# A decoder step on eight cores: the sample's pooled differences behind the first tile, row columns earlier, down products in another bank, and 144 unread matmuls

## The edit

The sample's window sums and head gains (GpSimd) and its pooled differences (VectorE) move behind the work of tile 0; the row columns and row spread of tile t+1 move ahead of the u projection of tile t+2, and VectorE's copy of the columns with them; the sample's down products go to bank 6 instead of bank 0 and drop a wait for the sample's states; 120 matmuls of the identity by itself into bank 7, which nothing reads, run ahead of the first transposes, 12 more between the sample's gate matmuls and the transposes of tile 0, and 12 ahead of the sample's k projection.

```diff
             te.wait_ge(S('pset'), PSET['ident_bf'])
+            def unread(count):
+                for _ in range(count):
+                    te.matmul(PS[7][:, 0:128], lhsT=ident_bf[:], rhs=ident_bf[:])
+            unread(120)
             xn_tr('xn', SAMP, 80)
             te.wait_ge(S('pset'), PSET['wgb'])
             gates(SAMP)
+            unread(12)
             xn_tr('xn', 0, 128)
+            unread(12)
             fm('k', SAMP)
...
                 if t in LATE_TR:
                     xn_tr('xn', n, 128)
                     numerators(t)
+                    row_columns(t + 1)
+                    row_spread(t + 1)
                     gates(n)
                 else:
...
                     numerators(t)
+                    if t + 1 < EARLY:
+                        row_columns(t + 1)
+                        row_spread(t + 1)
                 if n < NT:
                     fm('u', n)
...
                 if t + 1 < EARLY:
-                    row_columns(t + 1)
-                    row_spread(t + 1)
                     fm('q', n)
...
             def sample_down(n):
...
-                te.wait_ge(S('cs_drained'), 15)
...
-                        ins = te.matmul(PS[0][:, c * 64:(c + 1) * 64], lhsT=wdn[f // 4][:, f % 4, c * 128:(c + 1) * 128],
+                        ins = te.matmul(PS[6][:, c * 64:(c + 1) * 64], lhsT=wdn[f // 4][:, f % 4, c * 128:(c + 1) * 128],
...
             xnt(2)
-            ve.wait_ge(S('us_sums'), 1)
-            U4, Ua4, Ub4 = [b[:].rearrange("p (g j) i -> p g j i", j=16) for b in (Us, Usa, Usb)]
-            for g, src in enumerate((Ua4[:, 0], Ub4[:, 0], Ua4[:, 2], Ub4[:, 2])):
-                samp(stt(Zs[:, g, :].rearrange("p (j t) -> p j t", t=4), src[:, :, 15:19], 1.0 / WIN[g], U4[:, g, :, 15:19],
-                         ALU.mult, ALU.subtract), 'zs%d' % g)
...
                 den(t)
+                if t + 1 < EARLY:
+                    columns(t + 1)
...
-                if t + 1 < EARLY:
-                    columns(t + 1)
                 cf(t)
...
                 out_add(t, 1)
+                if t == 0:
+                    ve.wait_ge(S('us_sums'), 1)
+                    U4, Ua4, Ub4 = [b[:].rearrange("p (g j) i -> p g j i", j=16) for b in (Us, Usa, Usb)]
+                    for g, src in enumerate((Ua4[:, 0], Ub4[:, 0], Ua4[:, 2], Ub4[:, 2])):
+                        samp(stt(Zs[:, g, :].rearrange("p (j t) -> p j t", t=4), src[:, :, 15:19], 1.0 / WIN[g], U4[:, g, :, 15:19],
+                                 ALU.mult, ALU.subtract), 'zs%d' % g)
...
             queries(0)
             up_block(1)
-            ge.wait_ge(S('us_copy'), 1)
-            ge.wait_ge(S('spool_in'), 16)
...
             ge.wait_ge(S('hgB_in'), 16)
             head_gains(0, 1)
             head_gains(1, 2)
-            head_gains(SAMP, 3)
...
                     queries(t + 1)
+                if t == 0:
+                    ge.wait_ge(S('us_copy'), 1)
+                    ge.wait_ge(S('spool_in'), 16)
+                    ge.tensor_copy(out=Us[:, :, 15:19], in_=uSs[:].rearrange("p (a t) -> p a t", t=4)).then_inc(S('us_ready'), 1)
+                    ge.wait_ge(S('us_ready'), 1)
+                    tt(Usa[:, :, 1:19], Us[:, :, 1:19], Us[:, :, 0:18], ALU.add).then_inc(S('ss'), 1)
...
+                    tt(Usb[:, 32:48, 15:19], Usa[:, 48:64, 15:19], Usa[:, 48:64, 7:11], ALU.add)._wait_ge(S('ss'), 3).then_inc(S('us_sums'), 1)
+                    head_gains(SAMP, 3)
                 if t + 2 < NT:
                     head_gains(t + 2, t + 4)
```

More of the change, by code:

```diff
@@ L1458, in dve_program @@
                     ve.wait_ge(S('sd_filled'), 1)
-                    ve.tensor_copy(out=sdT[:].rearrange("p c t -> p (c t)"), in_=PS[0][:]).then_inc(S('sd_copied'), 1)
+                    ve.tensor_copy(out=sdT[:].rearrange("p c t -> p (c t)"), in_=PS[6][:]).then_inc(S('sd_copied'), 1)
                 if n >= 2 and half == 0:
@@ L1627, in pool_program @@
                     queries(t + 1)
+                if t == 0:
[4 more added lines that the diff above has]
+                    tt(Usa[:, :, 1:19], Us[:, :, 1:19], Us[:, :, 0:18], ALU.add).then_inc(S('ss'), 1)
+                    tt(Usb[:, :, 3:19], Usa[:, 16:64, 3:19], Usa[:, 16:64, 1:17], ALU.add)._wait_ge(S('ss'), 1).then_inc(S('ss'), 1)
+                    tt(Usa[:, 32:64, 7:19], Usb[:, 16:48, 7:19], Usb[:, 16:48, 3:15], ALU.add)._wait_ge(S('ss'), 2).then_inc(S('ss'), 1)
+                    tt(Usb[:, 32:48, 15:19], Usa[:, 48:64, 15:19], Usa[:, 48:64, 7:11], ALU.add)._wait_ge(S('ss'), 3).then_inc(S('us_sums'), 1)
+                    head_gains(SAMP, 3)
                 if t + 2 < NT:
```

## What the kernel has to compute

```python
def block(x, pool_ctx, pos, run_mlstm, norm1, w_in, b_gate, w_pool, pool_scale, head_gain, w_out,
          norm2, w_up, w_down):
    u, q, k, v, o, ig, lf = mixer_inputs(x, norm1, w_in, b_gate)    # rmsnorm, one projection 1024 -> 2568
    u_ext = jnp.concatenate([pool_ctx.astype(u.dtype), u], axis=1)
    pool_out = pool_mix(u_ext, pos, w_pool, pool_scale)             # (window sum / count - u) @ w_pool, windows 2, 4, 8, 16
    h, mstate = run_mlstm(q, k, v, ig, lf)                          # gated matrix memory, chunk by chunk
    x = x + mixer_output(pool_out, h, o, head_gain, w_out, x.dtype)
    x = x + channel_mixer(x, norm2, w_up, w_down)                   # relu(x w_up)^2 w_down, 1024 -> 4096 -> 1024
    return x, u_ext[:, -POOL_CTX:], mstate
```

## Where the time went without the edit

| | |
|---|---|
| median of three runs | 828.89 us |
| profiled execution, its own time | 825.5 us |
| its span (slowest core; all cores 819.3 to 824.4) | 824.4 us |
| TensorE matmuls busy | 760.3 us, 92% |
| VectorE / ScalarE / GpSimd busy | 401.8 / 358.7 / 175.5 us |
| TensorE busy, 50 to 60 us / granted clock | 7.28 us / 1.00 |
| 60 to 70 us | 4.43 us / 0.56 |
| 70 to 80 us | 10.00 us / 0.59 |
| 140 to 400 us | 251.00 us / 1.00 |
| 600 to 824 us | 213.83 us / 0.98 |

### One profiled run, no edit

One profiled execution on the slowest core, in us unless ns is written; L12 is line 12 of the kernel. 1 busy time (PEld: TensorE's weight loads), 2 busy tenths in 40 slices (PEclk: granted clock), 3 DMA queues, 4 the chain that ended last, 5 costly groups with the idle time before them and its releaser, 6 DMA issues.

```text
span 824.4 us, 19377 instructions; the slowest of 8 cores (819.3 to 824.4 us)
## 1 busy us (share of the span) xinstructions
PE 760.3 (92%) x6859; PEld 531.5 (64%) x6859; DVE 401.8 (49%) x902; ACT 358.7 (44%) x885; POOL 175.5 (21%) x228
## 2 busy tenths in 40 slices
PE   2878779999999999999999999989999999989997
PEld 2657657877877877877877777878444444464443
DVE  1555653666666766755756845633114233222212
ACT  4263665567567567567567565333001010101102
POOL 4063433133132132132131242121101010000000
PEclk9996999999999999999999999999999999989999
DMA  9998699332332332432312239989535757353411
GB/s 161 169 208 129 121 185 157 92 109 61 92 102 63 96 86 74 102 83 73 92 62 74 75 77 153 189 158 184 179 103 180 249 189 238 128 206 115 157 74 51
DMA packets 65693, 104.99 MB, mean 127 GB/s; under 512 B 23216, under 2 KB 38512, under 8 KB 63808
## 3 DMA queue, kind: packets, MB, share of 16 engines
q1 hardware_dynamic: 51344, 77.06, 29.9%
q0 software_dynamic: 13824, 26.35, 22.2%
q10 hardware_dynamic: 432, 0.35, 0.1%
HBM read 93.38 MB, written 36.70 MB: 158 GB/s over the span
## 4 chain that ended last, share of the span: by engine, by line
PE 84%; issue 5%; DVE 4%; ACT 3%; DMA 2%; POOL 1%; DVEq 0%; ACTq 0%; POOLq 0%
PE B L696 27%; PE B L374 25%; PE B L347 10%; PE B L500 7%; PE B L358 6%; DMA wk<-w_in 2%; PE B L328 1%; PE B L669 1%; PE B L381 1%; PE B L336 1%; PE B L414 1%; DVE xnT L1042 1%; ACT Dt L710 1%; PE B L660 0%; PE B L440 0%
## 5 line engine op out<-in xcount | busy, mean ns | idle before, releaser
L374 PE MATMUL B<-xn2T,wup 128*128 128x256 bf16 x2048 | 240.2, 274 | 6.4 <-ACT rr L710 3.1
L696 PE MATMUL B<-wdn,aTl 128*128 128x512 bf16 x1024 | 222.7, 379 | 0.0
L374 PEld LDWEIGHTS B<-xn2T,wup 128*128 128x128 bf16 x2048 | 197.2, 98 | 36.3 <-issue 9.9
L696 PEld LDWEIGHTS B<-wdn,aTl 128*128 128x128 bf16 x1024 | 99.5, 98 | 119.3
L1042 DVE TENSOR_TENSOR ast<-rr 128x512 bf16<-128x512 f32 x116 | 96.7, 838 | 118.1 <-ACT rr L710 109.6
L1042 DVE TENSOR_TENSOR xt<-xt,B 128x512 f32<-128x512 f32 (+1 forms) x68 | 46.6, 687 | 173.9 <-PE B L696 139.0
L710 ACT ACTIVATE rr<-B 128x512 f32<-128x512 f32 x132 | 78.2, 595 | 120.6 <-PE B L374 109.8
L710 ACT ACTIVATE junk<-xt 128x1024 bf16<-128x1024 f32 (+2 forms) x18 | 18.2, 1009 | 215.4 <-DVE xt L1042 215.4
L500 PE MATMUL B<-w_out_sb,mixT 128*128 128x512 bf16 (+1 forms) x272 | 61.6, 379 | 5.8 <-issue 2.8
L1497 POOL TENSOR_SCALAR_AFFINE_SELECT Dt<-Dt 128x512 f32<-128x512 f32 x16 | 10.5, 655 | 229.6 <-ACT Dt L710 209.9
L500 PEld LDWEIGHTS B<-w_out_sb,mixT 128*128 128x128 bf16 (+1 forms) x272 | 25.5, 98 | 40.5 <-issue 12.6
(11 more groups left out here) (232 smaller groups left out, 929.0 us busy)
## 6 DMA issues: line engine op xcount, KB each, us to landing
aTd<-ast SPq DMA_DIRECT2D x56, 256.0 KB, 2.7
aTl<-aTd SPq DMA_DIRECT2D x14, 1024.0 KB, 7.0
xt<-xp SPq DMA_DIRECT2D x16, 512.0 KB, 4.7
wup<-w_up POOLq DMA_DIRECT2D x8, 1024.0 KB, 21.4
wdn<-w_down POOLq DMA_DIRECT2D x32, 256.0 KB, 9.2
yp<-xt SPq DMA_DIRECT2D x15, 512.0 KB, 6.2
x2d<-xt SPq DMA_DIRECT2D x14, 512.0 KB, 2.9
xt<-x2d SPq DMA_DIRECT2D x14, 512.0 KB, 8.3
```

The source lines that it names most:

```text
L374: ins = te.matmul(b[:, hf * 256:(hf + 1) * 256], lhsT=wup[f // 4][:, k, (f % 4) * 128:(f % 4 + 1) * 128], rhs=xn2T[g % 2][:, k, :], start= ...
L696: ins = te.matmul(b[0:rows_, :], lhsT=av[:, f, 0:rows_], rhs=wdn[f // 4][:, f % 4, half * 512:(half + 1) * 512], start=f == 0, stop=f == 31)
```

## Measured

New time over old: 0.993, so faster.

The changed kernel took 823.49 us, the median of seven runs (818.41 to 827.99), against 829.37 us of seven runs of the kernel before on the same chip: ratio 0.993 (95% interval 0.9901 to 0.9959). It is about 6 us faster where 16 were forecast. Ratios here compare undisturbed runs alone, on both sides.

The account below looks back on a forecast made before the run. A chain through other engines was taken to bind TensorE around the first tile, mostly TensorE itself behind it. 9.5 - 1.5 + 3 + 4.5 + 0.5 = 16 us off 828.9 gave 813 us, 8 in 10 between 806 and 821.

Parts of the forecast that it names:

- first mechanism: Tile 0: sums and Zs moved behind its work let Pt start near 57 us, where TensorE waited 8.29 us until 65.57.
- Tile 0: First tile: Pt starts sooner, softplus moves up about 5.99 us; with clock kept and row columns sooner, ends about 9.5 us earlier.
- The differences ahead of tile 1: Ahead of tile 1's Pt: the four Zs operations come back there, 0.23 to 1.29 us each, about 1.5 us lost.
- Row columns earlier: Tiles 1 and 2: columns ahead of the u projection end most of tile 2's 2.1 us colL wait, perhaps 1 us in tile 1.
- The sample's down products: At the sample's down products: they lose their 4.5 us wait for C0f, counted as 4.5 us gained.
- The unread products: At the start: run while TensorE waits; if the clock rises during the 120, the first projections gain about 0.5 us.
- The stages behind pass it on: Behind the changed places: stages with TensorE over 95% busy pass the whole 16 us on to the end.

## Review

### Why the predicted gain came out too high

The forecast was a gain of 16 us, and the kernel gained 6. It was right in direction and in its first mechanism. The main cause of the measured gain is the one part that the prediction put first: with only the sample's sums and differences moved behind tile 0, the kernel came to 0.9927 of the time before (0.9898 to 0.9956), and the whole change to 0.993 (0.9901 to 0.9959). Of the 10 us that are missing, 2 belong to this part (9.5 - 1.5 = 8 forecast, 6 measured, with 8 still inside the interval). The other 8 are the three other parts, forecast at 3 + 4.5 + 0.5 us: together they add nothing that these intervals show. Term by term:

- **Tile 0, forecast at 9.5 us.** The mechanism was right: TensorE's wait for Pt fell from 8.3 to 0.8 us, and ScalarE's softplus, which the prediction moved up by 6 us, starts 4.4 us after the tile's first score matmul instead of 10.4. The rest of the 9.5, about 3.5 us, was to come from the clock and the row columns, and that size was read from one core. The page of the profile shows the slowest core, and that one was slow partly because its granted clock stayed low (0.59 in 70 to 80 us). Two of the eight cores took 30.1 us for tile 0; the others took 26.7 to 27.3, and the median went from 26.9 to 21.2 us, 5.8 us less. For a core like the profiled one 9 us would have been right (30.1 less 21.2). The kernel before, core 0 and core 5 (us, busy time by engine, PEclk, DMA share, GB/s):

```profile
core 0: us, PE busy (x) PEld busy (x) DVE busy (x) ACT busy (x) POOL busy (x), PEclk, DMA share, GB/s
60.00:70.00 10.00, 4.63 (x49) 4.56 (x50) 7.93 (x16) 3.29 (x14) 7.04 (x9) 0.66 1.06 185
70.00:80.00 10.00, 9.46 (x100) 6.62 (x100) 6.69 (x22) 5.31 (x17) 1.77 (x2) 1.00 0.87 131
...
core 5: us, PE busy (x) PEld busy (x) DVE busy (x) ACT busy (x) POOL busy (x), PEclk, DMA share, GB/s
60.00:70.00 10.00, 4.43 (x42) 4.46 (x43) 7.57 (x15) 3.18 (x13) 7.34 (x10) 0.56 1.06 182
70.00:80.00 10.00, 10.00 (x89) 9.11 (x87) 5.04 (x18) 4.37 (x13) 1.77 (x2) 0.59 0.92 138
```

  The clock before was back at 1.00 on core 0 by 70 us, while core 5 stayed at 0.50, the lower level, for most of the next 8 us. The two cores with 30.1 us were also the slowest two of the eight (824.4 and 823.3 us), which may be why, with the sums alone moved, the slowest core gained 6 us by the ratio and the median core 4.1; one profiled execution of each kernel doesn't settle it.
- **The differences ahead of tile 1, forecast at a loss of 1.5 us.** Tile 1 grew by 0.5 us. The four operations took 0.54 us on VectorE, with GpSimd idle beside nearly all of that, where three of the four had taken 1.29 us each with GpSimd at work. TensorE's wait for tile 1's Pt grew by 0.2 us, so how much of the 0.5 is theirs isn't shown.
- **Row columns earlier, forecast at a gain of 3 us.** Nothing. The step that failed counted the wait for colL, VectorE's copy of the columns, as if nothing else stood behind it. That wait went, but on six of the eight cores the same up product then waited 2.0 us for ScalarE, which reads the spread rows out of the same bank to compute Dt, and on the other two the q projection of that tile waited 2.7 to 2.8 us for ScalarE to empty the u bank. TensorE's idle time over the first three tiles is the same, 12.8 us with the columns early and 12.7 with them put back. With them put back the ratio to the kernel before was 0.9923, with them moved 0.993.
- **The sample's down products, forecast at 4.5 us.** The wait did go, 4.5 us on every core. But behind it the products run out of instructions after 176 of 256: the stop is 1.3 to 4.0 us long, and 3.9 on the slowest core, where the 80 products behind it also took 4.45 us at a granted clock of 0.50. The step that failed took the products behind the wait to run on freely. The packet with the next instructions starts only as a 1 MB load, issued as the products begin, lands (within 1.2 us of it on every core). Before, the load had been issued 4.9 us ahead of the first product, the first products ran at the lower clock, and seven of the eight cores had no stop. With the load held back, and what is issued behind it, the stop went on seven of the eight cores, and the whole kernel came to 0.9871 of the time before; with this part of the change alone the ratio was 0.9987, and 0.9904 with the load held back as well. So the wait had cost more than its 4.5 us: behind it the products took 10.27 us on the profiled core, with the granted clock at 0.50 for the first 6 us of them, and without wait and stop they took 7.57.
- **The unread products, forecast at 0.5 us.** Nothing: on six cores the clock that they raised at about 5 to 8 us fell again at 15 to 18, near the first projections, and on the profiled core eight gate matmuls took 1.05 us as before. On the two cores where it stayed up the scores of tile 0 came at 56.4 and 56.8 us, no earlier than the median before, 56.2. Without the unread products the ratio was 0.9913 (0.9882 to 0.9944).
- **"The stages behind pass it on."** This held: tiles 3 to 14 took 369.5 us before and 369.6 after, and with the sums alone the gain at the scores of tile 3 (143.4 to 139.1 us) was still 4.1 us at the end of the span (821.4 to 817.3, medians).

On the median core the stages of the kernel, from its start to its end, changed by 1.0 - 5.8 + 0.5 + 1.2 + 0.1 + 0.7 - 4.5 + 0.6 - 0.1 = -6.3 us; the medians of the spans differ by 5.7 us.

### What to carry to other kernels

The page of an eight-core kernel shows its slowest core, so its waits hold that core's bad luck too: take each stage from several cores before it goes into a sum. When a wait is taken away, ask what ran under its cover and what the engine will wait for next; here it was the fetch of TensorE's own instructions, and in the third tile ScalarE, which held the same up product for 2.0 us. Ask too what the wait did to the clock: the products behind the 4.5 us wait ran at 0.50. A dense run of small matmuls uses instructions quickly, and a large load started at the same moment can starve it: with that load held back by about 8 us, until they were done, the ratio went from 0.993 to 0.9871, about as much again as the change had gained.

### What the runs showed of the hardware

- TensorE's instructions come in 16 KB packets over the same DMA engines as the data, and the runs show how many make one: taking 288 instructions (144 products with their weight loads) away from the program ahead moved the stop by 32 instructions, from product 176 to 192, and the count of these packets fell by one, from 59 to 58, so that 288 less 32 = 256 make one packet. The Trainium skill's page Runtime: NRT & Kernel Launch, section Instruction fetch mechanics, states the same blocks, "16 KiB blocks (256 instructions)", and the trace agrees. The section also says that crossing a block is mostly hidden; here a crossing cost 1.3 to 4.0 us where a 1 MB load stood in the way.
- 256 sample products take 7.57 us without a stop at a granted clock of 1.00, 30 ns each. The sample's up products, as small, stop too: before, after product 195, for 0.8 to 4.6 us depending on the core; after the change, 15 products earlier, on seven of the eight cores. No run here took a load away from that place, so that its cause is the same is only likely.
